# Six chunks of the next expert's weights loaded into a second place, and copied by VectorE into the place the products read

## The chip, the cores and the metric

The program runs on one core of a Trainium2 chip. What counts is the device time of one execution, in microseconds (us). Before the change it is 3250.05 us, the median of three runs (3247.81 to 3250.87).

## What is computed

Two transformer blocks on 512 tokens of width 1024, in float32. The change lies in the first block's mixture of experts (`moe_ffn` in the reference). 32 experts each have a gate/up matrix of 1024 x 2048 and a down matrix of 1024 x 1024; every token goes to its four best experts. Cut to what matters:

```python
logits = xt @ p['w_router'] + p['b_router']
top_val, top_idx = lax.top_k(logits, TOP_K)          # 4 of 32 experts for each of 512 tokens
gates = jax.nn.softmax(top_val, axis=-1)
...                                                   # the slots of an expert, in blocks
def expert_block(args):
    e, x_b = args
    gu = x_b @ w_gu[e] + b_gu[e]
    gate = jnp.minimum(gu[..., ::2], SWIGLU_LIMIT)
    up = jnp.clip(gu[..., 1::2], -SWIGLU_LIMIT, SWIGLU_LIMIT)
    return ((up + 1.0) * (gate * jax.nn.sigmoid(SWIGLU_ALPHA * gate))) @ w_dn[e] + b_dn[e]
yb = lax.map(expert_block, (block_exp, xb))
y = zeros.at[slot_tok].add(yb * slot_g[:, None])
```

## The kernel before

The kernel is a chain of stages with a barrier between them; within a stage each engine runs its own list of instructions, and semaphores order them. The stages around the change: `norm_turn_stage` ("ffn") norms and turns the tokens; `route_stage` works out on VectorE, in one long chain of dependent small steps, which token goes to which slot of which block, and a table with the expert of every block; `experts` has a small stage, "moe_start", that gathers the first block's rows, and then the stage "moe", a loop over blocks; `combine` gathers the results.

A block is up to 64 rows of one expert. With these inputs there are 47 blocks: an expert with more than 64 rows has several, one after the other, and the router puts the large experts between the small ones. The weights of an expert are 12 chunks of 1 MB: chunks 0 to 7 for gate/up (0 to 3 its first half of columns, 4 to 7 the second), 8 to 11 for down. `expert_w` has one place for each chunk, 96 KB of every partition, and `load_first` (L1226) fills it with expert 0 during the norm stage.

In the loop, SP takes a signal `used` for each chunk and then calls the same chunk of the next block's expert into the same place (L1322 to L1324). If the next block has the same expert, the DMA is skipped by its condition `after != here`, and only signals. TensorE takes `arrived[i]` for each chunk (L1347, L1372). Order of a block on TensorE: `gate_up(0)`, `gate_up(1)`, `turn_act(0)`, the turn of the next block's gathered rows, `down(0)`, `turn_act(1)`, `down(1)` (L1382 to L1391). VectorE, for each half: bias add out of PSUM (L1435, which frees the PSUM bank by `gu_read`), clamps, the SwiGLU steps, `act_sb` (L1443); it has nothing else to do in the loop. ScalarE: sigmoid (L1397), the turned activations (L1401), the modulation of the next block's rows into `xgT` (L1279), the result `yb` (L1418) and its DMA, and the next bias (L1267). GpSimd: the next block's list of rows (L1330) and its gather, an indirect DMA (L1332).

`takes(engine, signal, n)` waits for n and takes n off again. All DMAs of weights stand in one queue, SP's, in the order of their calls.

Of the kernel before, what the change touches and what calls it, by code (L numbers as in the profile page):

```python
# [16 lines left out]
I32 = mybir.dt.int32  # L17
# [151 lines left out]
class LateModulation:  # L169
# [5 lines left out]
    def __init__(self, nc, held, ones):  # L175
        self.nc, self.ones = nc, ones
        self.cond = held.enter_context(nc.sbuf_tensor("late_cond_cols", [P, LATE, KD], F32))
        self.columns = held.enter_context(nc.sbuf_tensor("late_columns", [P, LATE * 4], F32))
# [454 lines left out]
def ffn_block(nc, d, g, ring, x, row_cols, ones):  # L633

    tiles = [x[:, m] for m in range(NT_X)]
    with ExitStack() as ffn:
        def sb(name, shape, dtype=F32):
            return ffn.enter_context(nc.sbuf_tensor(name, shape, dtype))

        gain, shift = sb("ffn_gain", [P, KD]), sb("ffn_shift", [P, KD])  # L640
        weight, slot_of = sb("weight_of", [P, NT_X, TOP_K]), sb("slot_of", [P, NT_X, TOP_K], U32)
        of_expert = sb("of_expert", [P, NT_X, N_EXP])
        token_of = sb("token_of", [P, LISTED], U32)
        table, n_blocks = sb("table", [1, P], I32), sb("n_blocks", [1, 1], I32)
        rows = nc.dram_tensor("normed_rows", (SEQ, D), F32).ap()
        y = sb("ffn_y", [P, NT_X, D])
        moving = ffn.enter_context(ExitStack())
        weights = ExpertWeights(nc, d, moving)
        routing = ffn.enter_context(ExitStack())
        hT = routing.enter_context(nc.sbuf_tensor("ffn_hT", [P, KD, SEQ], F32))  # L650
        tables = RouterTables(nc, d, routing)
        with stage(nc, "ffn_gain", "done") as (s, block):
# [5 lines left out]
            def _(dve):  # L658
# [3 lines left out]
        norm_turn_stage(nc, "ffn", tiles, None, [y[:, m] for m in range(NT_X)], hT,  # L662
                        lambda m, k: (gain[:, k:k + 1], shift[:, k:k + 1]), g.eps_col[:, 0:1], g.ident[:, :],
                        early=weights.load_first)
        route_stage(nc, tables, g, hT, ones, y, rows, weight, slot_of, of_expert, token_of, table, n_blocks)
        routing.close()
        slot_rows = experts(nc, d, g, weights, rows, gain, shift, token_of, table, n_blocks)
        moving.close()
        combine(nc, d, g, slot_rows, weight, slot_of, of_expert, y)
        row = sb("ffn_row", [P, D])  # L670
        rows_stage(nc, g, "ffn_rows", [row_cols[:, 1]], [row[:, :]], ones)
        add_normed_stage(nc, g, "post_ffn", [y[:, m] for m in range(NT_X)], tiles, row[:, :],
                         early=lambda sp: ring.call_first(sp, second_weights(d)))

# [306 lines left out]
CHUNKS = 12  # L981
LIMIT, ALPHA = 7.0, 1.702
# [22 lines left out]
def route_stage(nc, tables, g, hT, ones, xn, rows, weight, slot_of, of_expert, token_of, table, n_blocks):  # L1005
# [6 lines left out]
    with ExitStack() as held:  # L1012
# [29 lines left out]
        experti = sb("router_experti", [P, 1], I32)  # L1042
        ps = held.enter_context(nc.psum_tensor("router_ps", [P, NT_X, 512], F32))
        ps_r = held.enter_context(nc.psum_tensor("router_rank", [P, 1, 512], F32))
        with stage(nc, "route", "by_expert", "by_expert_kept", "logits", "negtop", "weight", "chosen", "rank", "chain", "expert",
                   "table", "slots", "hot", "listed", "rows", "at", "top", clear=(tables.loaded,)) as (s, block):
            @block.sync
            def _(sp):
                sp.wait_ge(s["expert"], 2)
                sp.dma_start(table[0:1, :], experti[:, 0:1]).then_inc(s["table"], 16)  # L1050
                sp.wait_ge(s["table"], 16)
# [43 lines left out]
            def _(dve):  # L1095
# [62 lines left out]
                step(nc.vector.tensor_scalar(many[:, 2:3], many[:, 2:3], -1.0, part[:, 0:1], ALU.add, ALU.min))  # L1158
# [5 lines left out]
                nc.vector.tensor_copy(experti[:, :], expert[:, 0:1]).then_inc(s["expert"], 1)  # L1164
# [53 lines left out]
class ExpertWeights:  # L1218


    def __init__(self, nc, d, held):
        self.w = held.enter_context(nc.sbuf_tensor("expert_w", [P, CHUNKS, 2 * D], F32))
# [1885 lines left out]
```

## Time and profile before

| | |
|---|---|
| median of 3 runs | 3250.05 us |
| the profiled execution | 3250.61 us |
| its span | 3248.8 us |
| TensorE busy | 2634.1 us, 81% |
| VectorE busy | 966.2 us, 30% |
| ScalarE busy | 758.9 us, 23% |
| GpSimd busy | 364.4 us, 11% |
| loads of `expert_w` | 576 DMAs of 1 MB (with those skipped) |
| TensorE, `moe_gu_ps` (L1350) | 683.1 us busy, 92.6 us idle ahead of them |
| TensorE, `moe_down_ps` (L1376) | 347.2 us busy, 67.4 us idle ahead of them |

The profile shows one execution. Times are counted from the start of its span. A matmul with float32 operands appears as two records; one chunk of gate/up weights is 8 records of 128x512. The timeline gives start, duration, engine, line, operation, the names of what is written and read, how many instructions of the kind follow each other (x64), and in brackets the engine's idle time ahead of them and what ended it (PEq, DVEq, ACTq: the engine's own sequencer, here at a wait in the loop). The windows give, for a stretch, its length, the busy time of each engine with its count of instructions, TensorE's granted clock as a share of 2.4 GHz, the DMA engines' busy share, and GB/s.

### The profile page before, as it was taken

The numbers are of one execution on the slowest core, as the hardware profiler recorded it, in microseconds if no ns is written. First come the engines' busy times: TensorE is split into PE (matmuls) and PEld (weight loads), VectorE is DVE, ScalarE is ACT, GpSimd is POOL, SyncE is SP. The second block draws the span as 40 slices with busy tenths as digits, with TensorE's granted clock in tenths as the row PEclk, the third lists the DMA queues.
The fourth block names the chain that finished last, engine by engine and source line by source line (L and its number), as shares of the span: only waits on it lengthen the run. The fifth ranks groups of instructions, "written<-read, shape, count | busy, mean of one in ns | idle before, by whom it ended". The sixth has DMA issues, their size and how long they took to land. (4 is left out here: it accounts for less than half of the span.)

```text
span 3248.8 us, 51694 instructions
## 1 busy us (share of the span) xinstructions
PE 2634.1 (81%) x19262; PEld 1295.7 (40%) x19262; DVE 966.2 (30%) x2193; ACT 758.9 (23%) x1718; POOL 364.4 (11%) x339
## 2 busy tenths in 40 slices
PE   6778686856789993889888988898889589778999
PEld 2445363635464442323332323333333244355444
DVE  1263636363246425111111111111111321354012
ACT  2123332333050002222221212222222211254100
POOL 0030302130060000000000000000000200144000
PEclk8888787877899996899999999999999789887999
DMA  5100000000317314699999999499969612001112
GB/s 196 54 25 22 6 22 6 22 2 3 115 47 278 120 52 185 259 400 368 364 369 383 363 401 365 163 368 400 373 265 370 240 67 78 28 1 53 52 52 78
DMA packets 118951, 569.55 MB, mean 175 GB/s; under 512 B 13809, under 2 KB 17393, under 8 KB 67217
## 3 DMA queue, kind: packets, MB, share of 16 engines
q1 hardware_dynamic: 97184, 510.21, 40.2%
q10 hardware_dynamic: 15472, 36.16, 3.5%
q0 software_dynamic: 6144, 20.98, 1.8%
q8 instruction: 119, 1.95, 0.3%
q14 instruction: 32, 0.25, 0.0%
HBM read 760.50 MB, written 16.52 MB: 239 GB/s over the span
## 5 line engine op out<-in xcount | busy, mean ns | idle before, releaser
L1350 PE MATMUL moe_gu_ps<-expert_w,xgT 128*64 128x512 f32 x3008 | 683.1, 597 | 92.6 <-PEq L1315 92.6
L1350 PEld LDWEIGHTS moe_gu_ps<-expert_w,xgT 128*64 128x64 f32 x3008 | 245.4, 137 | 522.1 <-issue 522.1
L1376 PE MATMUL moe_down_ps<-expert_w,actT 128*64 128x512 f32 x1504 | 347.2, 598 | 67.4 <-PEq L1315 67.4
L1435 DVE TENSOR_TENSOR biased<-moe_gu_ps,b_gu 128x512 f32<-128x512 f32 x94 | 65.0, 692 | 936.9 <-DVEq L1315 936.9
L1376 PEld LDWEIGHTS moe_down_ps<-expert_w,actT 128*64 128x64 f32 x1504 | 114.4, 136 | 239.8 <-issue 239.8
L1397 ACT ACT_TABLE_LOAD x47 | 60.3, 1283 | 425.3 <-ACTq L1315 425.3
L1856 PE MATMUL ahead_ps<-hT,x 128*128 128x256 f32 (+1 forms) x288 | 127.6, 541 | 23.6 <-PEq L57 23.6
L1330 POOL COPY tokens<-token_of 128x1 uint32 x47 | 8.5, 182 | 1126.6 <-POOLq L1315 1126.6
L1279 ACT ACTIVATE xgT<-moe_xg_ps,ffn_shift,ffn_gain 128x64 f32<-128x64 f32 x384 | 119.0, 424 | 42.2 <-PE moe_xg_ps L1273 42.2
L1401 ACT COPY actT<-moe_act_ps 128x256 f32<-128x256 f32 x94 | 35.0, 372 | 399.9 <-ACTq L1315 399.9
L386 PE MATMUL b2p_ps<-b_w,b_hT 128*128 128x512 f32 (+1 forms) x320 | 119.4, 535 | 1.8 <-PEq L57 1.8
L386 PE MATMUL gates_ps<-mix_w,hT 128*128 128x512 f32 x256 | 112.6, 596 | 0.7 <-PEq L57 0.7
L386 PE MATMUL b2g_ps<-b_w,b_hT 128*128 128x512 f32 x256 | 110.1, 592 | 0.7 <-PEq L57 0.7
L386 PEld LDWEIGHTS b2p_ps<-b_w,b_hT 128*128 128x128 f32 x320 | 57.8, 190 | 63.4 <-issue 63.4
L522 POOL TENSOR_SCALAR window_prob<-window_prob,window_col 128x512 f32<-128x512 f32 (+1 forms) x32 | 54.7, 1722 | 167.0 <-DVE window_col L507 167.0
L386 PEld LDWEIGHTS b2g_ps<-b_w,b_hT 128*128 128x128 f32 x256 | 48.6, 190 | 61.6 <-issue 61.6
L386 PEld LDWEIGHTS gates_ps<-mix_w,hT 128*128 128x128 f32 x256 | 47.8, 190 | 56.8 <-issue 56.8
L2176 POOL TENSOR_TENSOR aoff<-gb,solve_masks 128x512 f32<-128x512 f32 x45 | 57.1, 1286 | 93.8 <-PE solve_ps L2001 55.1
L386 PE MATMUL proj_ps<-mix_w,hT 128*128 128x256 f32 (+1 forms) x160 | 50.1, 476 | 21.0 <-DMA mix_w<-in_w_in_tok 21.0
L214 DVE SCALAR_TENSOR_TENSOR late_sums<-late_w,late_cond_cols,late_sums 128x512 f32<-128x512 f32 x84 | 63.1, 751 | 2.6
L1856 PEld LDWEIGHTS ahead_ps<-hT,x 128*128 128x128 f32 x288 | 49.0, 204 | 36.5 <-issue 28.3
L1443 DVE TENSOR_TENSOR act_sb<-up,sg 128x256 f32<-128x256 f32 x94 | 40.0, 425 | 68.3 <-DVEq L1315 68.3
(684 smaller groups left out, 3685.0 us busy)
## 6 DMA issues: line engine op xcount, KB each, us to landing
expert_w<-in_w_experts SPq DMA_DIRECT2D x576, 1024.0 KB
late_w<-in_w_late SPq DMA_DIRECT2D x12, 2048.0 KB, 8.5
b_gu<-in_b_experts ACTq DMA_DIRECT2D x96, 256.0 KB
b_w<-in_w_in SPq DMA_DIRECT2D x10, 2048.0 KB, 7.6
ada_w<-in_w_ada SPq DMA_DIRECT2D x6, 2048.0 KB, 13.0
slot_rows<-yb ACTq DMA_DIRECT2D x94, 128.0 KB, 6.1
mix_w<-in_w_in_tok SPq DMA_DIRECT2D x5, 2048.0 KB, 9.9
x<-in_w_rkv SPq DMA_DIRECT2D x5, 1536.0 KB, 7.3
```

The source lines that it names most:

```text
L214: nc.vector.scalar_tensor_tensor(out, w, c, out, ALU.mult, ALU.add).then_inc(s["late_sum"], 1)
L386: last = nc.tensor.matmul(ps[:, t % 4, 0:chunk["width"]], chunk["lhs"][m](k), ring.slot(c)[:, k, 0:chunk["width"]], start=start, stop=stop)
L522: nc.gpsimd.tensor_scalar(prob[:, p % 3, j, 0:wide(p)], prob[:, p % 3, j, 0:wide(p)], c(p, INV, j), None, ALU.mult).then_inc(s["shared"], 1)
L1279: last = nc.scalar.activation(xgT[:, k, :], ps_xg[:, k % 4, at:at + SLOTS], ACT.Identity, scale=gain[:, k:k + 1], bias=shift[:, k:k + 1])
L1350: last = nc.tensor.matmul(ps_gu[SLOTS * j:SLOTS * j + SLOTS, half, :], xgT[:, k, :], w[:, i, at:at + 512], start=(k == 0), stop=(k == KD - 1),
L1376: last = nc.tensor.matmul(ps_dn[SLOTS * j:SLOTS * j + SLOTS, :], actT[:, half, q, SLOTS * a:SLOTS * a + SLOTS], w[:, i, at:at + 512], star ...
L1397: nc.scalar.activation(sg[:, :], ga[:, :], ACT.Sigmoid, scale=ALPHA).then_inc(s["sig"], 1)
L1401: nc.scalar.copy(actT[:, half, :, :], ps_act[:, half, 0:256].rearrange("p (q t) -> p q t", q=2)) \
L1435: step(nc.vector.tensor_tensor(biased[:, :], ps_gu[:, half, :], b_gu[:, half, :], ALU.add))
L1443: nc.vector.tensor_tensor(act_sb[:, half, :], up[:, :], sg[:, :], ALU.mult).then_inc(s["acted"], 1)
L1856: last = self.nc.tensor.matmul(self.ps[:, group % 2, 0:n], self.w[:, k, i * P:(i + 1) * P], self.hT[:, k, lo:lo + n], start=(k == 0), stop ...
L2176: nc.gpsimd.tensor_tensor(flat(m.aoff[:, l % 2]), m.gb[:, :, :, 0, :].rearrange("p a q t -> p (a q) t"), eight(masks[:, 2 + l, :]), ALU.mu ...
```

## The change

- `ExpertWeights.w` holds chunks 0 to 5 twice (`STAGED` = 6): places 0 to 5, which the products read, and places 6 to 11, the staged place. Chunks 6 to 11 have a tensor of their own, `w_rest`, with one place each. `load_first` loads six chunks; `w_rest` of the first expert is loaded in "moe_start".
- The table gets two more rows, worked out by eleven more steps of the router's chain and brought by two more small DMAs: the expert *following*, which is the next expert in an expert's first block and the block's own expert in the others; and *to*, which is 0 in an expert's last block and 6 in the others.
- SP, in each block: six staged chunks of `following`, each after a signal `stage_free`, skipped unless `following != here`; then chunks 6 to 11 of the next block's expert as before, after `used`.
- VectorE, in each block after the second half's `act_sb`: for each staged chunk, take `arrived[i]`, copy place 6+i to place `to`+i (in a block that isn't its expert's last one this is the staged place itself), and signal `moved` and `stage_free`.
- TensorE takes `moved` for chunks 0 to 5 and `arrived[i]` for the others.
- To make room, `y` and the weight ring of the second block are allocated after the experts, the normed tokens lie in a tensor that is given back after routing, and `of_expert` lies where the modulation's columns were.

```diff
     def load_first(self, sp):
-        for i in range(CHUNKS):
+        for i in range(STAGED):
             sp.dma_start(self.w[:, i], self.source[0, i]).then_inc(self.arrived[i], 16)
...
+                last_block = many[:, 3:4]
+                step(nc.vector.tensor_scalar(last_block, many[:, 2:3], -1.0, None, ALU.add))
+                step(nc.vector.tensor_scalar(many[:, 2:3], last_block, part[:, 0:1], None, ALU.min))
...
+                step(nc.vector.scalar_tensor_tensor(tmp[:, :], starts[:, :], part[:, 0:1], ends[:, :], ALU.is_equal, ALU.mult))
+                step(nc.vector.tensor_reduce(many[:, 0:1], tmp[:, :], AX.X, ALU.max))
+                step(nc.vector.tensor_tensor(many[:, 0:1], many[:, 0:1], part[:, 0:1], ALU.max))
+                step(nc.vector.tensor_scalar(many[:, 0:1], many[:, 0:1], last_block, None, ALU.min))
+                step(nc.vector.scalar_tensor_tensor(tmp[:, :], starts[:, :], many[:, 0:1], iota[:, 0:N_EXP],
+                                                    ALU.is_le, ALU.mult))
+                step(nc.vector.scalar_tensor_tensor(tmp[:, :], ends[:, :], many[:, 0:1], tmp[:, :], ALU.is_gt, ALU.mult))
+                step(nc.vector.tensor_reduce(expert[:, 1:2], tmp[:, :], AX.X, ALU.add))
+                step(nc.vector.tensor_scalar(tmp[:, :], ends[:, :], -1.0, part[:, 0:1], ALU.add, ALU.is_equal))
+                step(nc.vector.tensor_reduce(many[:, 1:2], tmp[:, :], AX.X, ALU.max))
+                step(nc.vector.tensor_scalar(expert[:, 2:3], many[:, 1:2], -float(STAGED), float(STAGED), ALU.mult, ALU.add))
...
         with stage(nc, "moe_start", "tokens", "xg_turned", "set", pool_dma=(gathered,)) as (s, block):
+            @block.sync
+            def _(sp):
+                for i in range(STAGED, CHUNKS):
+                    sp.dma_start(w_rest[:, i - STAGED], weights.source[0, i]).then_inc(arrived[i], 16)
+                for i in range(STAGED):
+                    takes(sp, arrived[i], 16)
+                    sp.sem_inc(moved, 1)
+                sp.sem_inc(stage_free, STAGED)
...
                 with sp.Fori(0, turns) as v:
-                    for i in range(CHUNKS):
+                    for i in range(STAGED):
+                        takes(sp, stage_free)
+                        sp.dma_start(w[:, STAGED + i], weights.source[following, i],
+                                     cond=(following != here)).then_inc(arrived[i], 16)
+                    for i in range(STAGED, CHUNKS):
                         takes(sp, s["last_used"] if i == CHUNKS - 1 else s["used"])
-                        sp.dma_start(w[:, i], weights.source[after, i], cond=(after != here)).then_inc(arrived[i], 16)
+                        sp.dma_start(w_rest[:, i - STAGED], weights.source[after, i],
+                                     cond=(after != here)).then_inc(arrived[i], 16)
...
-                        if k % 2 == 0:
+                        if k % 2 == 0 and i < STAGED:
+                            takes(pe, moved)
+                        elif k % 2 == 0:
                             takes(pe, arrived[i], 16)
...
-                            if half == 1 and k == 0 and j == 0:
-                                last.then_inc(s["used"], 1)
-                        if k % 2 and k < KD - 1:
+                        if k % 2 and k < KD - 1 and i >= STAGED:
                             last.then_inc(s["used"], 1)
...
-                with dve.Fori(0, turns):
+                with dve.Fori(0, turns) as v:
+                    to = dve.value_load(table[0:1, 2, bass.ds(v, 1)], min_val=0, max_val=STAGED)
...
+                    for i in range(STAGED):
+                        takes(dve, arrived[i], 16)
+                        step(nc.vector.tensor_copy(w[:, bass.ds(to + i, 1), :], w[:, STAGED + i:STAGED + i + 1, :]))
+                        nc.vector.sem_inc(moved, 1)
+                        nc.vector.sem_inc(stage_free, 1)
```

## Rows read from the trace of the kernel before

**Rows 1.** The page's head.

```profile
span 3248.8 us, 51694 instructions
```

**Rows 2.** Windows: the whole expert stage, and a stretch inside it (columns as above).

```profile
1314.00:2548.00 1234.00, 1077.79 (x4888) 399.16 (x4888) 191.56 (x470) 273.21 (x658) 54.29 (x93) 1.00 0.90 349
...
2068.00:2084.00 16.00, 14.83 (x72) 5.94 (x70) 4.08 (x10) 5.23 (x13) 1.16 (x2) 1.00 0.00 0
```

**Rows 3.** Timeline of TensorE in the expert stage; left out what lies between.

```profile
1547.70 13.93 PE L1350 MATMUL moe_gu_ps<-expert_w,xgT 128*64 128x512 f32 x64
...
1561.84 0.60 PE L1273 MATMUL moe_xg_ps<-ident,xg 128*128 128x128 f32 x4
...
1571.05 13.93 PE L1350 MATMUL moe_gu_ps<-expert_w,xgT 128*64 128x512 f32 x64
...
1594.39 3.63 PE L1350 MATMUL moe_gu_ps<-expert_w,xgT 128*64 128x512 f32 x16
...
1607.28 1.94 PE L1350 MATMUL moe_gu_ps<-expert_w,xgT 128*64 128x512 f32 x8 [0.49 <-PEq L1315]
1609.71 1.94 PE L1350 MATMUL moe_gu_ps<-expert_w,xgT 128*64 128x512 f32 x8 [0.49 <-PEq L1315]
...
1657.29 13.93 PE L1350 MATMUL moe_gu_ps<-expert_w,xgT 128*64 128x512 f32 x64
...
1766.07 13.93 PE L1350 MATMUL moe_gu_ps<-expert_w,xgT 128*64 128x512 f32 x64
...
1841.90 3.63 PE L1350 MATMUL moe_gu_ps<-expert_w,xgT 128*64 128x512 f32 x16
```

**Rows 4.** Windows around one stop of the loads, and around a block boundary.

```profile
1544.00:1545.00 1.00, 0.86 (x4) 0.40 (x6) 0.00 (x0) 1.00 (x5) 0.18 (x1) 1.00 0.47 197
1547.00:1549.00 2.00, 2.00 (x13) 0.72 (x10) 0.00 (x0) 0.58 (x1) 0.00 (x0) 1.00 0.48 131
1551.00:1552.00 1.00, 1.00 (x7) 0.36 (x5) 0.00 (x0) 0.00 (x0) 0.00 (x0) 1.00 0.62 121
1568.00:1574.00 6.00, 6.00 (x30) 2.41 (x28) 0.00 (x0) 2.26 (x7) 1.01 (x2) 1.00 1.02 313
1574.00:1590.00 16.00, 15.65 (x76) 6.22 (x72) 4.08 (x10) 2.49 (x4) 0.00 (x0) 1.00 1.02 427
```

**Rows 5.** Timeline of VectorE, second half of the block at 1547.70.

```profile
1564.13 0.43 DVE L1443 TENSOR_TENSOR act_sb<-up,sg 128x256 f32<-128x256 f32 x1 [0.26 <-DVEq L1315]
```

**Rows 6.** Groups by line and shape on VectorE: count | busy us, mean ns | idle before.

```profile
L211 DVE TENSOR_SCALAR late_sums<-late_w,late_cond_cols 128x512 f32<-128x512 f32 x12 | 5.8, 482 | 2.0 <-DMA late_w<-in_w_late 1.8
L281 DVE TENSOR_SCALAR ffn_y<-x,ffn_stat 128x1024 f32<-128x1024 f32 x4 | 3.0, 753 | 0.1
L1198 DVE TENSOR_TENSOR router_in_block<-router_slot_iota,router_place 128x2048 f32<-128x2048 f32 x1 | 2.3, 2291 | 0.0
```

**Rows 7.** Timeline of the router's chain on VectorE, and of TensorE behind it.

```profile
1282.71 0.19 DVE L1160 TENSOR_TENSOR router_tmp<-router_tmp,router_iota 128x32 f32<-128x32 f32 x1
1282.94 0.24 DVE L1161 TENSOR_SCALAR router_key<-router_ends,router_many 128x32 f32<-128x32 f32 x1
...
1294.38 7.09 PE L1078 MATMUL router_ps<-router_of_block,router_in_block 128*128 128x65 f32 x32 [21.41 <-DVE slot_of L1209]
```

**Rows 8.** Timeline of GpSimd's gathers, and of TensorE behind the first one.

```profile
1303.66 1.17 POOL L1295 DMA_INDIRECT xg<-normed_rows,tokens  x1 [339.39 <-DVEq L57]
1308.48 1.12 PE L1273 MATMUL moe_xg_ps<-ident,xg 128*128 128x128 f32 x4 [7.01 <-DMA xg<-normed_rows,tokens]
...
1568.82 0.98 POOL L1332 DMA_INDIRECT xg<-normed_rows,tokens  x1 [0.78 <-POOLq L1315]
```

**Rows 9.** DMA issues by line: count, median us from issue to landing.

```profile
xg<-normed_rows,tokens POOLq DMA_INDIRECT x48, 7.7
```

**Rows 10.** Timeline of VectorE and ScalarE at the end of the last block.

```profile
2540.32 0.42 DVE L1443 TENSOR_TENSOR act_sb<-up,sg 128x256 f32<-128x256 f32 x1 [0.26 <-DVEq L1315]
2548.56 1.22 ACTq L1421 DMA_DIRECT2D slot_rows<-yb  x2
```

More of the change, by code:

```diff
@@ L630, in _, with ffn_block @@
             nc.vector.tensor_copy(row_cols[:, 2, :], g.ada2[:, 16:24, 0]).then_inc(s["done"], 1)
-def ffn_block(nc, d, g, ring, x, row_cols, ones):
+def ffn_block(nc, d, g, whole, room, x, row_cols, ones):
     tiles = [x[:, m] for m in range(NT_X)]
@@ L661, in _ @@
                 nc.vector.tensor_copy(shift[:, :], g.ada[:, 24:32, 0]).then_inc(s["done"], 1)
-        norm_turn_stage(nc, "ffn", tiles, None, [y[:, m] for m in range(NT_X)], hT,
+        norm_turn_stage(nc, "ffn", tiles, None, [xn[:, m] for m in range(NT_X)], hT,
                         lambda m, k: (gain[:, k:k + 1], shift[:, k:k + 1]), g.eps_col[:, 0:1], g.ident[:, :],
                         early=weights.load_first)
-        route_stage(nc, tables, g, hT, ones, y, rows, weight, slot_of, of_expert, token_of, table, n_blocks)
+        route_stage(nc, tables, g, hT, ones, xn, rows, weight, slot_of, of_expert, token_of, table, n_blocks)
         routing.close()
@@ L668, in ffn_block @@
         moving.close()
+        ring = WeightRing(nc, "b2_w", whole)
+        y = ffn.enter_context(nc.sbuf_tensor("ffn_y", [P, NT_X, D], F32))
         combine(nc, d, g, slot_rows, weight, slot_of, of_expert, y)
-        row = sb("ffn_row", [P, D])
+        row = ffn.enter_context(nc.sbuf_tensor("ffn_row", [P, D], F32))
         rows_stage(nc, g, "ffn_rows", [row_cols[:, 1]], [row[:, :]], ones)
@@ L673, in ffn_block @@
                          early=lambda sp: ring.call_first(sp, second_weights(d)))
+    return ring
 def mix_inputs(nc, d, g, hT):
@@ L1049, in _ @@
                 sp.wait_ge(s["expert"], 2)
-                sp.dma_start(table[0:1, :], experti[:, 0:1]).then_inc(s["table"], 16)
-                sp.wait_ge(s["table"], 16)
+                for j in range(3):
+                    sp.dma_start(table[0:1, j, :], experti[:, j:j + 1]).then_inc(s["table"], 16)
+                sp.wait_ge(s["table"], 48)
             @block.tensor
@@ L1252, in experts, with weight @@
         biased = sb("biased", [P, 512])
+        w_rest = sb("expert_w_rest", [P, CHUNKS - STAGED, 2 * D])
         ga, up, sg = (sb(x, [P, 256]) for x in ("ga", "up", "sg"))
+        def weight(i, columns):
+            return w[:, i, columns] if i < STAGED else w_rest[:, i - STAGED, columns]
         act_sb = sb("act_sb", [P, 2, 256])
@@ L1262, in experts @@
         gu_read, xg_free, xgT_made = sem("gu_read"), sem("xg_free"), sem("xgT_made")
-        carried = [stored, bias_here, gu_read, xg_free, xgT_made]
+        moved, stage_free = sem("chunk_moved"), sem("stage_free")
+        carried = [stored, bias_here, gu_read, xg_free, xgT_made, moved, stage_free]
         def load_bias(act, expert, **when):
@@ L1312, in experts @@
                    "dn_made", "yb_made", "xg_here", "xg_turned", "copied", "step", pool_dma=(gathered,)) as (s, block):
-            def takes(engine, signal, n=1):
-                engine.wait_ge(signal, n).then_inc(signal, -n)
             @block.sync
@@ L1377, in down @@
                                                         actT[:, half, q, SLOTS * a:SLOTS * a + SLOTS],
-                                                        w[:, i, at:at + 512], start=(i == 8 and a == 0),
+                                                        weight(i, slice(at, at + 512)), start=(i == 8 and a == 0),
                                                         stop=(i == CHUNKS - 1 and a == 1), skip_group_check=True)
@@ L2944, in build_program @@
         mixing_block(nc, d, g, late, x, row_cols, ones[:, :])
-        ring = WeightRing(nc, "b2_w", whole)
-        ffn_block(nc, d, g, ring, x, row_cols, ones[:, :])
+        ring = ffn_block(nc, d, g, whole, late.room, x, row_cols, ones[:, :])
         second_block(nc, d, g, ring, x, row_cols, ones[:, :], out)
```

42 lines of the change are left out of this document (24 added, 18 removed).

## The prediction

> **What bounds the kernel now.** The page gives the span [rows 1]; the stretch from the first product of the expert stage to the last one is 1234 us of it [rows 2], and the change lies almost wholly there. In that stretch the stage has two streams that could each set its end. The reader should see first, in the timeline of TensorE, what a block costs when nothing is late: the block that starts at 1547.70 is followed by the next at 1571.05, so it takes 23.35 us, with eight gate/up chunks of 13.93 / 8 = 1.74 us each. Then, in the block at 1594.39, the products come in bundles of one chunk, 2.43 us from start to start (1607.28, 1609.71): TensorE waits for every chunk, and 2.43 us is the DMA's pace for one [rows 3]. 47 blocks at 23.35 are 1097 us, so 1234 - 1097 = 137 us of the stage are waits for weights.
>
> The windows of the stage then show why the DMA, busy 0.90 of the time [rows 2], is not simply the bound: it stops. While a block runs whose expert goes on in the next block, nothing may be loaded, since the only place is in use. I call such a block N and a block that is its expert's last one L. From the timeline of all blocks and the DMA's stops the order can be read: 10 experts with two blocks (N L), one with four, one with three, 20 with a single one, so 47 blocks, 32 experts and 12 stops. Mostly the pattern is N L L L (one two-block expert and two single ones) or N L L. From one restart of the loads to the next they take 1657.29 - 1547.70 = 109.6 us (1657.29 to 1766.07: 108.8) and 1841.90 - 1766.07 = 75.8 us [rows 3], against 93.4 and 70.1 without waits. As DMA work: 36 chunks x 2.43 = 87.5 plus a stop plus 14.7, and 24 x 2.43 = 58.3 plus a stop plus 10.1. The stop is 7.4 us of the weight stream (last bytes near 1544.5, full stream again near 1552), and inside it lie the gather and the stored rows of the block boundary, about 1.9 us of DMA time (0.48 of two us, 0.62 of one, and their like) that cost nothing there [rows 4]. The 14.7 and 10.1 are about 4.6 us for every L block: bias, gather and stored rows take turns with the weights (313 GB/s for six us against 427 afterwards [rows 4]). So the stage is bound by **DMA work plus one stop per group**, not by TensorE: even without the stop a group of four has 102.2 us of DMA work against 93.4 of products, a group of three 68.4 against 70.1.
>
> **The change, part by part.**
> *The look-ahead.* In an expert's first block the six staged chunks of the next one are loaded. That removes the stop between N and L. But the code puts two new waits in its place. First, VectorE makes its six copies in every block; in an N block each goes from the staged place onto itself, and still waits for the staged chunk's arrival, and TensorE takes `moved` for chunks 0 to 5 in every block. So an L block after an N block, whose weights are all present, can't begin its chunk i before chunk i of the *next* expert has landed. Second, chunks 6 to 11 have one place still, and are called only when L has used chunk 6. So the DMA stops again, now inside L: from the landing of staged chunk 5 come its copy, 1.7 us; the products of chunks 5 and 6, 2 x 1.74; and signal, issue and start of the stream, about 2.1 (in the old stop chunk 0 was used at 1547.70 + 1.74 = 1549.4 and the stream was full near 1552, 2.6 later, SP's table read included [rows 3, 4]): 7.3 us. The old stop was 7.4. **The stop moves, it doesn't go.** And the 1.9 us of gather and stored rows that lay inside the old stop now fall among staged chunks and delay them. A group's DMA work with its stop is then 102.2 + 1.9 + 7.3 = 111.4 us against 93.4 of products, and 68.4 + 1.9 + 7.3 = 77.6 against 70.1: the DMA stays behind, so L does wait for it. Per group +1.9 - 0.1 = +1.8, and 12 groups make +22 us. Bounds: 0, if the stop's steps overlap by 2 us more than I count; +36, if chunk and copy follow each other 1.2 us worse per group.
>
> *The copy's price.* No row shows a 128x2048 copy within SBUF. The nearest with one SBUF input are 482 ns for 512 columns and 753 for 1024, so 271 per 512, and 753 + 2 x 271 = 1295 for 2048; with two inputs 2048 columns took 2291 [rows 6]. I take 1.3, since a copy has one input; the other end is 2.29. To it come the waits and two signals, about 0.4 (one wait ahead of `act_sb` cost 0.26 [rows 5]): 1.7 us, below the 2.43 at which chunks land, so the DMA and not VectorE paces them. The copies start when `act_sb` of the second half is made, 1564.56 - 1547.70 = 16.9 us into a block [rows 5], and need 10.2 us, to +27.1. The next block starts at +23.35 with chunk 0 moved at +18.6 and asks for chunk 5 at +32, so they are hidden in a block whose chunks are there; VectorE is next wanted at +30.3. At 2.29 + 0.4 = 2.7 they would end at +33 and pace an L block themselves.
>
> *Queued behind the new waits.* On VectorE the next block's bias add stands behind the copies; TensorE and ScalarE wait for it. In an L block after N it starts about as late as the gate/up products end, so 0 to 1 us per group, within the bounds above. SP calls staged chunks, then 6 to 11, in order: its extra table read hides behind a full DMA queue. VectorE's own read of the table stands ahead of a bias add that is 7 us away.
>
> *GpSimd.* At 1568.82, 21.1 us into the block, it issues the gather for the next block but one step [rows 8], while copies run. The gather's median is 7.7 us [rows 9]; TensorE takes it at +37.5 (14.1 us into the next block, 1561.84 [rows 3] in the undisturbed one). If GpSimd got nothing done until the copies end at +27.1, it would land at +34.8: 2.7 us to spare, so 0.
> The Trainium skill, SBUF — State Buffer, section "Who interferes with whom", speaks against this change: a VectorE copy that uses both port pairs shuts GpSimd out for the whole instruction, and with it the writing of descriptors for DMAs that GpSimd issues. By that rule each gather moves back by up to the 6 us just reckoned, and the sum stays the same. The trace of before can't show it, as it has no long copy beside a gather.
>
> *Routing.* Eleven more dependent VectorE steps ahead of `slot_of`, for which TensorE waits 21.41 us [rows 7]. Steps of 32 columns follow each other in 0.23 us (1282.71 to 1282.94): 11 x 0.23 = **+2.5 us**, on the path. The table's two extra DMAs hide: they follow soon after 1283, and the next stage's gather is at 1303.66 [rows 8].
>
> *Start.* Chunks 6 to 11 of the first expert were loaded during routing, now they start with the stage that gathers the first rows. That gather landed 1308.4 - 1303.66 = 4.8 us after its issue on an idle DMA, against 7.7 under load [rows 8, 9], and everything waits for it: **+2.9** (0 to 2.9). The chunks themselves need 6 x 2.43 = 14.6 us from about 1303 and are wanted from 1314 + 2.9 + 6 x 1.74 = 1327 [rows 2]: hidden.
>
> *End.* VectorE's six copies after the last block: 2540.74 + 10.2 = 2550.9, where ScalarE ended the stage at 2549.8 [rows 10]: **+1.1**. The moved allocations of `y` and the ring change no order of work: 0.
>
> **Sum:** 22 + 2.5 + 2.9 + 1.1 = +28.5 us. The profiled execution took 3250.6 us (span 3248.8 plus 1.8 around it), the median of the three runs is 3250.05, so the sum stands for either: 3279 us, 0.9% slower.
>
> **Rivals.**
> A, *the look-ahead works.* If the staged chunks land before L begins, L isn't held and the stop lies beside products. The 111.4 and 77.6 above speak against it; for it, the DMA stands at 0.00 for 16 us in the long run of N blocks [rows 2], where six chunks fit. Price: a group falls from work plus stop to work alone, the boundary's included, -7.4 + 1.9 = -5.5, 12 groups -66, plus the 6 us at the other places: about 3190 us, and 3220 if half the groups do so. It decides if the DMA work of an L block is some 3 us less than I reckon.
> B, *wash.* The stop's steps overlap more than I count: stage 0, and 6.5 at the other places: 3257 us.
> C, *VectorE paces L*, with copies at 2.29 us, or at less with GpSimd and VectorE in each other's way. Six chunks then come at 2.7 instead of 2.43, 1.6 us a group, and the bias add behind them up to 1.2 us later: 12 x 1.6 to 12 x 2.8, so 19 to 34 more than 3279: 3298 to 3313.
> D, *late gathers.* If C's long copies (to +33) also keep GpSimd waiting, a gather lands at +40.7 where it is wanted at +37.5: 3.2 us in each of some 25 blocks without other waits, 80 us: 3360. This is where the rule of the Trainium skill's SBUF — State Buffer, "Who interferes with whom", would lead.
>
> **How the numbers follow.** Forecast 0.58, A 0.10, B 0.11, C 0.17, D 0.04. About 0.2% (6.5 us) is what a measurement of this kernel can tell from no change. Slower by more: C, D, the forecast but for its weak end (0.03) and half of B, 0.81 in all, of which I give 0.79; faster by more: A, 0.10; between them 0.11. Range 3248 to 3313: it takes in the forecast's bounds (3257 to 3293), B and C, and leaves out A and D, 0.14.
>
> **What would show it.** Right: VectorE copies into `expert_w`, 282 of them, near 1.3 us; TensorE's bundles at 2.43 us in the L block after an N block, waiting for `moved`, where before that block ran in 23.35; single-expert blocks with fewer waits; in 1 us windows the DMA near 0 some 8 us into such an L block and not ahead of it; TensorE's wait ahead of the lists at 23.9 instead of 21.4; the first gather later. Wrong: L after N at 23.35 (then A), copies over 2 us (C), waits ahead of the turns of gathered rows (D).

## The result, and the profile after

The changed kernel takes 3291.08 us (median of four runs, 3289.85 to 3294.35) where the kernel before takes 3250.46 us beside it: a ratio of 1.0123, 95% interval 1.0104 to 1.0141, so 34 to 46 us slower. The forecast was slower, 3279 us. The profiled execution took 3289.85 us, its span is 3288.0 us against 3248.8 [rows 1].

First the page of the changed kernel: its head, the copies, and the products that now wait for copies, as groups of "line engine operation | busy us, mean ns | idle before".

```profile
span 3288.0 us, 53881 instructions
...
L1490 DVE COPY expert_w<-expert_w 128x2048 f32 x282 | 347.6, 1233 | 439.9 <-DVEq L1314 439.9
L1395 PE MATMUL moe_gu_ps<-expert_w,xgT 128*64 128x512 f32 x2256 | 534.8, 615 | 110.4 <-PEq L1314 110.1
L1301 PE MATMUL moe_xg_ps<-ident,xg 128*128 128x128 f32 x192 | 29.3, 276 | 12.5 <-DMA xg<-normed_rows,tokens 12.5
```

282 copies of 1.233 us each. The idle time ahead of the gate/up products grew from 92.6 to 110.4 us only, less than the 40 us lost: in bundles of one chunk the records themselves are longer (1.94 us for eight), so part of a wait is shown as busy time. Lengths of blocks are the safer measure: from the start of one block's products to the next's.

The expert stage now runs from 1316.77 to 2588.85, 1272.1 us; before it was 1233.5 (1313.98 to 2547.46). That is +38.6 us and nearly all there is. The rest: 2.6 for the router, 5.5 for the first gather, 0.7 at the end, -2.7 behind it, and -5.5 ahead of the router, where the change does nothing (in the stretch from 400 to 600 us the granted clock was 0.88 here and 0.82 in the execution of before; that this is the reason isn't shown). The sum is 39.2, the difference of the spans. The stretch ahead of the stage moves the stage's start between 1308 and 1326 us from one execution to another in the runs below, so stages are compared with stages.

By kinds of block, all 47 of them: the eleven blocks that follow an expert's first block (but one: block 2, where the start is still undisturbed) run 28.5 us, where they ran 23.35: +56. The second of two single-expert blocks fell from some 33 us to 30: -21. The rest is +3. The timeline of TensorE shows one of the held blocks, an L whose twelve chunks are all there; the times are to be laid beside the L of before at 1657.29 in one piece of 13.93 us [rows 3].

```profile
1666.09 1.94 PE L1395 MATMUL moe_gu_ps<-expert_w,xgT 128*64 128x512 f32 x8 [2.17 <-PEq L1314]
1669.10 1.94 PE L1395 MATMUL moe_gu_ps<-expert_w,xgT 128*64 128x512 f32 x8 [1.08 <-PEq L1314]
...
1677.32 1.94 PE L1395 MATMUL moe_gu_ps<-expert_w,xgT 128*64 128x512 f32 x8 [0.54 <-PEq L1314]
1679.78 1.94 PE L1395 MATMUL moe_gu_ps<-expert_w,xgT 128*64 128x512 f32 x8 [0.52 <-PEq L1314]
1681.51 3.63 PE L1395 MATMUL moe_gu_ps<-expert_w_rest,xgT 128*64 128x512 f32 x16
...
1694.56 10.50 PE L1395 MATMUL moe_gu_ps<-expert_w,xgT 128*64 128x512 f32 x48
```

VectorE in the same block: the copies onto themselves for which those products wait, and, from 1687.99 on, the copies of its own end, whose chunks are there.

```profile
1675.80 1.23 DVE L1490 COPY expert_w<-expert_w 128x2048 f32 x1 [1.24 <-DVEq L1314]
1678.25 1.23 DVE L1490 COPY expert_w<-expert_w 128x2048 f32 x1 [1.23 <-DVEq L1314]
...
1687.99 1.22 DVE L1490 COPY expert_w<-expert_w 128x2048 f32 x1
1689.76 1.23 DVE L1490 COPY expert_w<-expert_w 128x2048 f32 x1 [0.55 <-DVEq L1314]
```

And the windows: the stage, and the loads around that block (last two columns: DMA share, GB/s), the counterpart of [rows 4].

```profile
1317.00:2589.00 1272.00, 1097.95 (x4888) 400.81 (x4886) 534.46 (x750) 273.36 (x657) 63.84 (x93) 0.98 0.87 340
...
1660.00:1666.00 6.00, 3.80 (x16) 1.14 (x16) 1.23 (x1) 2.79 (x9) 1.16 (x2) 1.00 1.01 420
...
1677.00:1678.00 1.00, 0.68 (x4) 0.40 (x6) 0.02 (x1) 0.00 (x0) 0.00 (x0) 1.00 0.06 25
1678.00:1684.00 6.00, 5.48 (x26) 1.95 (x24) 2.84 (x5) 1.62 (x2) 0.00 (x0) 1.00 0.00 0
1684.00:1686.00 2.00, 1.95 (x12) 0.81 (x8) 1.12 (x2) 0.45 (x2) 0.00 (x0) 1.00 0.62 123
1686.00:1690.00 4.00, 3.70 (x17) 1.38 (x18) 2.73 (x6) 0.42 (x2) 0.00 (x0) 1.00 1.01 391
```

No gap at the boundary any more (1660 to 1666, 1.01), and a stop of 9.1 us inside L: the stream falls off at 1676.9 and is full again at 1686. (The last packets run on to 1677.6.) With the DMA share summed over windows of 1 us, the DMA worked 1104.5 us in the stage of before, and the remaining 129.0 of the stage it stood; now it works 1110.7 and stands 161.3. So the stage carries the same work with 32 us more of standing still.

Router and first gather, the counterparts of [rows 7, 8]:

```profile
1291.60 7.09 PE L1086 MATMUL router_ps<-router_of_block,router_in_block 128*128 128x65 f32 x32 [24.04 <-DVE slot_of L1231]
...
1311.20 1.12 PE L1301 MATMUL moe_xg_ps<-ident,xg 128*128 128x128 f32 x4 [12.51 <-DMA xg<-normed_rows,tokens]
```

### The profile page after: what moved, and what is told of

Its sections match the earlier page's. It is cut to its first block and busy times, and to the rows that moved or that the text cites. A ratio compares the mean times of both kernels' runs of the same rounds, so it can differ in the third digit from the quotient of the medians.

```text
span 3288.0 us, 53881 instructions
## 1 busy us (share of the span) xinstructions
PE 2645.3 (80%) x19262; PEld 1289.7 (39%) x19262; DVE 1312.7 (40%) x2487; ACT 759.4 (23%) x1718; POOL 375.9 (11%) x339
## 5 line engine op out<-in xcount | busy, mean ns | idle before, releaser
L1395 PE MATMUL moe_gu_ps<-expert_w,xgT 128*64 128x512 f32 x2256 | 534.8, 615 | 110.4 <-PEq L1314 110.1
L1490 DVE COPY expert_w<-expert_w 128x2048 f32 x282 | 347.6, 1233 | 439.9 <-DVEq L1314 439.9
L1419 PE MATMUL moe_down_ps<-expert_w_rest,actT 128*64 128x512 f32 x1504 | 351.6, 602 | 67.9 <-PEq L1314 67.9
L1395 PEld LDWEIGHTS moe_gu_ps<-expert_w,xgT 128*64 128x64 f32 x2256 | 183.7, 140 | 457.0 <-issue 456.9
L1419 PEld LDWEIGHTS moe_down_ps<-expert_w_rest,actT 128*64 128x64 f32 x1504 | 114.7, 137 | 242.7 <-issue 242.7
L1395 PE MATMUL moe_gu_ps<-expert_w_rest,xgT 128*64 128x512 f32 x752 | 171.5, 593 | 0.0
L1395 PEld LDWEIGHTS moe_gu_ps<-expert_w_rest,xgT 128*64 128x64 f32 x752 | 63.2, 137 | 99.0 <-issue 99.0
L523 POOL TENSOR_SCALAR window_prob<-window_prob,window_col 128x512 f32<-128x512 f32 (+1 forms) x32 | 54.8, 1725 | 165.0 <-DVE window_col L508 165.0
```

Source lines behind the costliest of these rows:

```text
L523: nc.gpsimd.tensor_scalar(prob[:, p % 3, j, 0:wide(p)], prob[:, p % 3, j, 0:wide(p)], c(p, INV, j), None, ALU.mult).then_inc(s["shared"], 1)
L1395: last = nc.tensor.matmul(ps_gu[SLOTS * j:SLOTS * j + SLOTS, half, :], xgT[:, k, :], weight(i, slice(at, at + 512)), start=(k == 0), stop= ...
L1419: last = nc.tensor.matmul(ps_dn[SLOTS * j:SLOTS * j + SLOTS, :], actT[:, half, q, SLOTS * a:SLOTS * a + SLOTS], weight(i, slice(at, at + 5 ...
L1490: step(nc.vector.tensor_copy(w[:, bass.ds(to + i, 1), :], w[:, STAGED + i:STAGED + i + 1, :]))
```

## The experiments

The theory: a group's time is its transfers plus one stop; the change moves the stop into the held block and puts the boundary's transfers, which the old stop took in, among the weights. Each run is compared with the changed kernel's 3291 us and with the kernel before as measured beside it (3248 to 3251 us).

### The hold taken away

In a block that isn't its expert's last, VectorE neither waits nor copies, and SP takes `stage_free` only where it loads:

```diff
-                    for i in range(STAGED):
-                        takes(dve, arrived[i], 16)
-                        step(nc.vector.tensor_copy(w[:, bass.ds(to + i, 1), :], w[:, STAGED + i:STAGED + i + 1, :]))
-                        nc.vector.sem_inc(moved, 1)
-                        nc.vector.sem_inc(stage_free, 1)
+                    with dve.If(to == 0):
+                        for i in range(STAGED):
+                            takes(dve, arrived[i], 16)
+                            step(nc.vector.tensor_copy(w[:, i:i + 1, :], w[:, STAGED + i:STAGED + i + 1, :]))
+                            nc.vector.sem_inc(moved, 1)
+                            nc.vector.sem_inc(stage_free, 1)
+                    with dve.If(to != 0):
+                        nc.vector.sem_inc(moved, STAGED)
...
-                    for i in range(STAGED):
-                        takes(sp, stage_free)
-                        sp.dma_start(w[:, STAGED + i], weights.source[following, i],
-                                     cond=(following != here)).then_inc(arrived[i], 16)
+                    with sp.If(following != here):
+                        for i in range(STAGED):
+                            takes(sp, stage_free)
+                            sp.dma_start(w[:, STAGED + i], weights.source[following, i]).then_inc(arrived[i], 16)
...
+                for i in range(STAGED):
+                    sp.sem_inc(arrived[i], 16)
```

The last two lines stand behind the loop, for the last block's waits.

> A block that is not the last of its expert neither waits for the staged chunks nor copies; only the expert's last block does, and SyncE takes the six places only where it loads into them. Everything is still computed. Theory (the change moved the stop into the block after an expert's first one): the eleven held blocks of 28.5 us fall to 23.35 (56.9 us in all), the stretch with no transfer inside them goes, and a part comes back as waits in the blocks that follow; the stage cannot fall under its transfers (0.87 of 1272 us, 1107) or its products (47 x 23.35, 1097). Time 3190 to 3235 us, so under the kernel before. Rival 1 (the copies themselves are what costs): 90 of 282 copies go, a third of the stage's 38.6 us, 3278 us. Rival 2 (the hold only hides waits that are due to the transfers anyway): 3280 to 3292 us, the 23.35 us blocks paid for by longer ones next to them.

Measured: 3215.59 us (3214.63 to 3218.24), 0.9894 of the kernel before (0.9871 to 0.9918): 75 us under the changed kernel and faster than both. The stage takes 1186.8 us; the DMA works 1107.3 and stands 79.5. Its windows, the whole stage, the block that was held, and the last three blocks of the four-block expert; then that held block's products:

```profile
1319.00:2506.00 1187.00, 1077.05 (x4888) 407.97 (x4888) 420.27 (x656) 272.85 (x657) 90.70 (x93) 0.99 0.93 364
1651.15:1674.50 23.35, 22.21 (x106) 8.90 (x104) 8.89 (x14) 5.82 (x14) 2.41 (x2) 1.00 1.00 366
2035.78:2105.82 70.04, 66.64 (x314) 26.57 (x312) 17.04 (x34) 17.45 (x42) 4.73 (x6) 1.00 0.38 138
...
1651.15 10.50 PE L1397 MATMUL moe_gu_ps<-expert_w,xgT 128*64 128x512 f32 x48
1661.45 3.63 PE L1397 MATMUL moe_gu_ps<-expert_w_rest,xgT 128*64 128x512 f32 x16
```

All fifteen blocks that follow a block of the same expert run 23.35 us, and the DMA stands still almost only in the runs of three and four blocks (43 of the 79.5 us in the last window), at the start and in the last block. The hold was the cause; what it hid was not due to the transfers anyway, as the second rival had it.

### Copies of 64 columns

```diff
-                        step(nc.vector.tensor_copy(w[:, bass.ds(to + i, 1), :], w[:, STAGED + i:STAGED + i + 1, :]))
+                        step(nc.vector.tensor_copy(w[:, bass.ds(to + i, 1), 0:64], w[:, STAGED + i:STAGED + i + 1, 0:64]))
```

> The copies move 64 of 2048 columns, with the same waits and signals; the rest of the moving is left out. Theory: of a held block's six copies one only lies in the stretch with no transfer, the last (1.23 us, which falls to 0.1 to 0.2 us), so 12 x 1.1 = 13 us go: 3278 us (3270 to 3285), and the held blocks stay over 27 us. Rival 1 (VectorE's copies pace the held block, or slow the transfers beside them): 6 x 1.1 us in each of 12 held blocks, or the stage's whole 38.6 us, go: 3250 us or less. A rival on the copies' harm to GpSimd's gathers says the same, with the gather instruction back at 0.98 us from 1.16.

Measured: 3274.85 us, 16 under the changed kernel. The stage takes 1256.7 us, 15.4 less (the profiled execution's start of the stage is 9 us later). The copies, and the block that is held at 1671.03 with the start of the next one:

```profile
L1490 DVE COPY expert_w<-expert_w 128x64 f32 x282 | 54.8, 194 | 590.2 <-DVEq L1314 590.2
...
1671.03 1.94 PE L1395 MATMUL moe_gu_ps<-expert_w,xgT 128*64 128x512 f32 x8 [1.13 <-PEq L1314]
...
1699.48 10.50 PE L1395 MATMUL moe_gu_ps<-expert_w,xgT 128*64 128x512 f32 x48
```

A copy takes 0.19 us now instead of 1.23; one for each of twelve stops makes 12.5 us of the 15.4, and the held blocks still run 28.5 us. So the copies' own time is some 16 of the 41 us, about what one copy a stop gives, and far from the rival's 41.

### Four chunks staged

```diff
-STAGED = 6
+STAGED = 4
```

> Four chunks staged instead of six. Theory (a group's time is its transfers and one stop, and the stop holds one landing and one copy whatever their number): 3291 us, 6 either way. Rival 1 (each copy costs): a third of them gone, 12 x 2 x 1.3 to 1.8 us, 3250 to 3260 us.

Measured: 3296.29 us (3295.76 to 3300.09), the stage 1274.0 against 1272.1. A third of the copies less, and no gain: it isn't their number. The waits moved: the held blocks run 26.9 us instead of 28.5, and the second of two single-expert blocks 31.8 instead of 30.2, so what counts is the time of a group and not the length of the held block.

### Loads called in the expert's last block

```diff
-                        sp.dma_start(w[:, STAGED + i], weights.source[following, i],
-                                     cond=(following != here)).then_inc(arrived[i], 16)
+                        sp.dma_start(w[:, STAGED + i], weights.source[after, i],
+                                     cond=(after != here)).then_inc(arrived[i], 16)
```

> The six staged chunks are called in the expert's last block instead of its first (the next block's expert is loaded), with all waits and copies as they are. Theory: while a block that is not the last runs, nothing is under way to the place beside, so its copies onto themselves wait for nothing and the block after it runs 23.35 us; the stretch with no transfer goes back to the boundary ahead of it, shorter than the 7.4 us of before, as six loads are called at once at the block's start and not behind its products: 3250 + 8 (routing and first gather) + 1 (end) - 12 x 2 = 3235 us (3225 to 3262). Rival 1 (the copies cost the time): all 282 are still made, 3280 to 3292 us.

Measured: 3264.78 us (3261.03 to 3271.58). The blocks after an N run 23.35 us again with all copies made, as expected, and 26 us of the loss are gone; the time is 3 us over the bound given. The stop didn't become shorter. SP's timeline shows why, for the block that starts at 1658.61; below it two windows.

```profile
1662.42 3.79 SPq L1362 DMA_DIRECT2D expert_w<-in_w_experts  x6
...
1656.00:1658.00 2.00, 2.00 (x12) 0.63 (x10) 1.46 (x2) 1.08 (x4) 1.21 (x1) 1.00 0.00 0
1658.00:1664.00 6.00, 6.00 (x30) 2.41 (x28) 2.92 (x3) 0.58 (x1) 0.00 (x0) 1.00 0.43 104
```

SP calls the first of the six 3.8 us into the block, since it comes there only after its last call of the block before (which waits for the last product) and three reads of the table. From the last bytes at 1655.8 to the full stream at 1664 the stop is 8.2 us, against 7.4 before; I had expected 2 us less than those. The stage takes 1251.6 us, 18 more than before: twelve stops that are 0.8 us longer would make 10 of it, and where the rest goes isn't shown.

### Transfers put into the old stop

768 KB a block from DRAM to DRAM, called by ScalarE behind `xgT`, in the kernel before and in the changed one:

```diff
...
                     modulate()
+                    takes(act, beside_done, 32)
+                    for j in range(2):
+                        act.dma_start(beside[j, bass.ds(v * P, P), :],
+                                      weights.source[0, 0][:, 768 * j:768 * j + 768]).then_inc(beside_done, 16)
                     takes(act, s["dn_made"])
...
```

> The kernel before, with 768 KB a block of extra transfers (DRAM to DRAM, read by nobody), called by ScalarE behind its last xgT of the block, so that they start about 1.5 us later, ahead of the block's own row stores. Theory (the twelve stops of before, 7.4 us at the boundary from the last weight to the next, take in what goes at the boundary): 35 boundaries pay 1.5 to 1.9 us, the twelve of a stop nothing: +53 to +66 us, and in the trace the groups' stops keep their length. Rival (boundary traffic costs the same everywhere): 47 boundaries pay, +70 to +89 us.

> The changed kernel with the same extra transfers. Theory (weights are under way at every boundary now, and the stop inside the held block takes in nothing): all 47 pay: +70 to +89 us, 12 to 23 us more than in the kernel before. Rival (what was moved out of the stop costs nothing; only the stop's own length does): the same as in the kernel before, within 6 us.

Measured: 3299.9 us for the first, 49 over the kernel before; 3370.7 us for the second, 80 over the changed one. The first is 4 us under the range of its theory, the two differ by 31 us, more than the 12 to 23 expected. By stages, which leave out the moving start: +54.8 (1233.5 to 1288.3) and +76.2 (1272.1 to 1348.3), both within their ranges and 21 apart. Windows over the same 8.5 us of the stop, kernel before and kernel before with the transfers, and then the inner stop of the changed kernel with them; below them the L block behind the old stop, and the held block with the start of the next one:

```profile
1653.80:1662.30 8.50, 8.50 (x40) 3.33 (x42) 0.00 (x0) 2.63 (x8) 1.16 (x2) 1.00 0.40 101
...
1665.50:1674.00 8.50, 8.49 (x40) 3.37 (x42) 0.00 (x0) 2.67 (x9) 1.16 (x2) 1.00 0.70 189
...
1706.50:1714.00 7.50, 6.54 (x30) 2.53 (x32) 3.15 (x7) 1.70 (x2) 0.00 (x0) 1.00 0.02 9
...
1669.01 13.93 PE L1353 MATMUL moe_gu_ps<-expert_w,xgT 128*64 128x512 f32 x64
...
1693.92 1.94 PE L1398 MATMUL moe_gu_ps<-expert_w,xgT 128*64 128x512 f32 x8 [2.18 <-PEq L1316]
...
1724.18 10.50 PE L1398 MATMUL moe_gu_ps<-expert_w,xgT 128*64 128x512 f32 x48
```

The old stop takes them in: 0.40 to 0.70 in 8.5 us, and the L block behind it still runs 23.35 us. Over the stage the standing falls from 129.0 to 79.6 us. In the changed kernel the inner stop stays empty (0.02), the standing falls only from 161.3 to 148.8, and each held block takes 1.77 us more (30.25 for 28.48). So what goes at the boundary was taken in by the old stop and has to be paid for in the changed kernel, which supports the prediction's +1.9 a group.

An earlier pair asked the same with the block's rows stored four times:

```diff
...
-                    for j in range(2):
-                        act.dma_start(slot_rows[bass.ds(v * SLOTS, SLOTS), 512 * j:512 * j + 512],
-                                      yb[SLOTS * j:SLOTS * j + SLOTS, :].bitcast(I32)).then_inc(stored, 16)
+                    for rows_out in [slot_rows] + again:
+                        for j in range(2):
+                            act.dma_start(rows_out[bass.ds(v * SLOTS, SLOTS), 512 * j:512 * j + 512],
+                                          yb[SLOTS * j:SLOTS * j + SLOTS, :].bitcast(I32)).then_inc(stored, 16)
...
```

> The kernel before, with every block's 256 KB of result rows stored four times, three of them to places that nobody reads: 768 KB more a block, 1.9 us at the 400 GB/s of the stage. Theory: the twelve stops of before lie at the boundary at which the rows go out and take them in, so only the other 35 boundaries pay: 35 x 1.9 = 66 us, and up to 24 us more where the stores outlast the stop: 3300 to 3340 us. Rival (a block's stores cost the same wherever they fall): 47 x 1.9 = 89 us, 3340 us, and the same difference as in the changed kernel.

> The changed kernel, with every block's rows stored four times in the same way. Theory: no boundary is without weights any more and the stop inside the held block takes in no stores, so all 47 boundaries pay: 47 x 1.9 = 89 us, 3375 to 3385 us, which is 12 to 23 us more than the same stores cost the kernel before. Rival (what went among the weights at the boundaries is nothing to the time, only the longer stop is): the difference made by the stores is the same in both kernels, within 6 us.

Measured: 3316.08 us (+67) and 3365.14 us (+74); the stages +73.4 and +69.6. The second is 10 us under the range of its theory, and the two differ by 7 us, or by -4 by stages. This pair decides nothing, and by itself would have spoken for the rival. ScalarE's timeline shows that the added stores come too late for the stop: near the block that starts at 1676.18 they are issued from 1678.79 to 1682.78, and the weights are back at 1681.7.

### The first gather ahead of the six loads

In SP's list of "moe_start":

```diff
-                for i in range(STAGED, CHUNKS):
-                    sp.dma_start(w_rest[:, i - STAGED], weights.source[0, i]).then_inc(arrived[i], 16)
...
+                sp.wait_ge(gathered, 16)
+                for i in range(STAGED, CHUNKS):
+                    sp.dma_start(w_rest[:, i - STAGED], weights.source[0, i]).then_inc(arrived[i], 16)
```

> The six loads into expert_w_rest at the start of the expert stage are called only once the first gather has landed. Theory (the gather is late because its bytes share the transfer engines with six 1 MB loads called just ahead): TensorE's wait ahead of the first turn of gathered rows falls from 12.51 to about 7.0 us, as before the change; the six chunks land 2.43 us apart from then on and are in place when block 0 reaches them, so the stage starts 5.5 us earlier: 3285 us (3281 to 3291). Rival (the wait is due to the instructions put between, not to the loads): the wait stays at 12 us and over.

Measured: one run, 3300.25 us, 9 over the range given, with the router 10 us later than in the changed kernel's profile. TensorE's timeline:

```profile
1315.68 1.11 PE L1301 MATMUL moe_xg_ps<-ident,xg 128*128 128x128 f32 x4 [7.00 <-DMA xg<-normed_rows,tokens]
...
1373.00 1.94 PE L1396 MATMUL moe_gu_ps<-expert_w,xgT 128*64 128x512 f32 x8 [2.16 <-PEq L1314]
```

The wait is 7.00 us, as before the change: the loads were what held the gather up. But the time isn't won. Everything is called later, so block 1 runs 26.6 us and block 2, at 1373.00, is a held one of 28.5 already. From the router's product to the stage's end it takes 1297.4 us (1301.59 to 2599.04), and 1297.3 in the changed kernel, one execution each. So the 5.5 us that I expected to win come back as waits, as in the rival of the next run. That run has the hold gone as well:

> Both repairs: blocks that are not the last of their expert neither wait nor copy, and the first gather lands ahead of the six loads. Everything is still computed. Theory: the two lie in different stretches and add up: 3216 - 5.5 = 3210 us (3205 to 3215), about 1.2% under the kernel before. Rival (a stage that starts earlier gives its gain back as waits for the six chunks that are called later): 3213 to 3218 us, with waits in block 0 over the 2 us of now.

Measured: 3216.35 us (3210.21 to 3228.59), no different from 3215.59. The profiled execution has it 5.3 us shorter from the router's product on (1206.8 for 1212.1), which fits the theory; the median lies in the rival's range, and the times scatter too much to decide.

### Eight chunks staged, without the hold

`STAGED = 8`, and `used` is no longer signalled for chunk 7; the rest is the run without the hold.

> The kernel of the run without the hold, with eight chunks staged instead of six (two more copies for each of 32 experts). Everything is still computed. Theory: without the hold the transfers stand still only where an expert has three or four blocks, in its last block's run-up (43 and 22 us), at the start (8 us) and in the last block; everywhere else they bound the time, and the extra copies lie beside products. Two more chunks ahead, 4.9 us, are gained at three places: 3216 - 15 = 3201 us (3196 to 3209). Rival (each copy made costs): 3216 us or over, up to 3216 + 64 x 1.7 = 3325 us.

Measured: 3275.78 us (3268.35 to 3284.93), 60 over the run with six: far from my 3201. Not the copies' own time, though: the windows of the block at 1658.66, the first copy of its end, and its first products with down weights,

```profile
1658.66:1670.50 11.84, 11.84 (x58) 4.79 (x56) 2.04 (x5) 2.28 (x3) 0.00 (x0) 1.00 1.00 416
1670.50:1676.00 5.50, 5.15 (x28) 2.16 (x26) 2.52 (x6) 0.79 (x2) 0.00 (x0) 1.00 0.09 25
...
1675.44 1.22 DVE L1491 COPY expert_w<-expert_w 128x2048 f32<-128x2048 f32 x1
...
1673.74 3.65 PE L1419 MATMUL moe_down_ps<-expert_w_rest,actT 128*64 128x512 f32 x16 [0.35 <-PEq L1314]
```

show a stop inside L again, without any hold. The stream of the eight staged chunks runs out from 1670.5 on; the next place to come free is chunk 8's, whose products begin 15.1 us into the block (1673.74), while with six it is chunk 6's, whose products begin 10.3 us into it (1661.45). Over the same block of the run with six (1651.15 to 1674.50) the share is 1.00. The DMA stands 144.8 us in the stage instead of 79.5, and the N blocks behind pay (34.1 us for 28.5). I had counted two more places ahead and overlooked that they are taken from those that come free early.

## Why the prediction was right, point by point

**Right in its sign and mechanism.** "The stop moves, it doesn't go": the windows show it at 1677 to 1686 inside L, 11 us into it where the prediction's signs said 8, and no gap at the boundary. The L block runs in bundles 2.5 to 3.0 us apart; without the hold it is back at 23.35 us and the kernel at 3216. The +1.9 for what the old stop took in is supported by the pair with transfers in the stop: 21 us apart by stages, 1.8 for each of twelve.

**Too small in size: +28.5 forecast, +40.6 measured.** The mis-sized terms:

- *The stop inside L*, 7.3 forecast, 9.1 measured. Its parts in the rows above: from where the stream falls off to the start of the copy 1.35 us, which I hadn't counted at all (0.7 until the last packet is there, 0.66 from that to the copy); the copy and its signal 1.53 (forecast 1.7); the products of chunks 5 and 6 3.47 (3.48); to the full stream 2.75 (2.1). Part of this is a mixed measure: the 7.4 of the old stop was counted from where the stream falls off, the 7.3 from the landing. So a group loses 1.9 + 1.7 = 3.6 us instead of 1.8; the eleven groups with a held block make 40 of it, where the stage lost 38.6. The prediction's upper bound of +36 was made for this ("chunk and copy follow each other 1.2 us worse per group"): landing and copy are just those 1.2 us, and the start of the stream 0.65 on top; the stage went 2.6 us over that bound.
- *The first gather*, +2.9 forecast, +5.5 measured: landing took 10.3 us (1300.88 to 1311.20), not the 7.7 of [rows 9], which is a median beside one stream of weights under way. The cause is shown (7.00 without the loads). What the prediction didn't see is that the two can't both come first: with the hold in place, a gather that is 5.5 us earlier is paid for by weights that are later, in the one run that shows it.

**Luck:** that the total lies within the forecast's own bounds (3257 to 3293). In the two profiled executions the router, the first gather, the stage and the end lost 2.6 + 5.5 + 38.6 + 0.7 = 47.4 us, which would be 3297; 8.2 us came back ahead of the router and behind the stage, where no cause in the change is shown.

**Right:** the copy, 1.23 us (1.3 extrapolated from two narrower rows; the 2.29 of the two-input form was no guide); copies following each other at 1.77 us (1.7); the router, 24.04 - 21.41 = 2.6 (2.5); the end, 0.7 (1.1); the second single-expert blocks' waits fewer. One reading is off, and no sum rests on it: 14.7 us for three L blocks and 10.1 for two are 4.9 and 5.05 each, not 4.6.

**The rivals.** A, the look-ahead works, fell because the hold is there. Its price, 3190 us with every L block free, was some 26 us too low: in the run without the hold they all are, and it is at 3216. B fell with the stop at 9.1. C fell: the DMA paces the held block, since copies of 0.19 us leave it at 28.5. D fell: the turns of gathered rows waited 12.5 us in all, the first one's.

Behind D stands the rule of the Trainium skill, SBUF — State Buffer, section "Who interferes with whom": a VectorE copy that uses both port pairs, if it issues first, keeps GpSimd out for the whole instruction. Rows of the run without the hold, VectorE and then GpSimd:

```profile
1671.26 1.23 DVE L1493 COPY expert_w<-expert_w 128x2048 f32<-128x2048 f32 x1 [0.44 <-DVEq L1314]
...
1671.30 1.22 POOL L1375 COPY tokens<-token_of 128x1 uint32 x1 [21.57 <-POOLq L1314]
1673.31 1.70 POOL L1377 DMA_INDIRECT xg<-normed_rows,tokens  x1 [0.78 <-POOLq L1314]
```

GpSimd's copy of one column, 0.18 us otherwise, ends with VectorE's copy, and its gather takes 1.70 us instead of 0.98. These rows agree with the rule of a lock for the whole instruction. In that run 24 of the 47 such copies start while a VectorE copy runs; all 24 end with it. In the changed kernel only one does: about half of the others fall into the 0.55 us between two copies (0.20 us on average), and the gather takes 1.16 us on average; beside copies of 64 columns it is 0.98. The lock moves a gather by up to 1.8 us, where 8.7 were to spare (21.1 + 7.7 us against 37.5; the prediction's 2.7 is what a wait for all six copies would have left), so it cost no time here.

## What to carry to other kernels

A look-ahead is worth what its signals let through: ask of every wait that it adds in which iterations the waiting engine needs the thing; here a copy of a place onto itself kept eleven blocks waiting for weights that they don't use, and leaving it out turned a loss of 41 us into a gain of 33 over the kernel before. Before moving a stop of the DMA, list every step from the last byte to the next full stream, and what the stop takes in for nothing where it is. And ask which place comes free next when the staged ones are full: two more chunks staged cost 60 us.

## What the runs showed of the hardware

- From the end of a 1 MB load's last packet to the start of the VectorE copy that waits for it passed 0.66 us (1677.59 to 1678.25), and 0.66 to 0.74 in all eleven held blocks of the changed kernel.
- Two float32 copies of 128x2048 within SBUF take 1.23 us each, 1.77 us from start to start with a wait for the first's own completion and two signals between them.
- A GpSimd copy of one column that starts while such a copy runs ends with it: in the run without the hold it took 1.20 to 1.23 us in these 24 cases, and 0.18 in the 23 others.
- With six loads of 1 MB called just ahead, the first product that needs the first gather started 10.3 us after the gather's issue (1300.88 to 1311.20), and 4.8 us after it where the loads came later (1310.87 to 1315.68).
